# Head norms of the first projection with tokens on partitions, identity products at three places, and twelve modulation tiles dealt out anew

## The chip, the cores and the metric

The kernel runs on one core of one Trainium2 chip. The time is the device time of one execution in microseconds, and a version's time is the median of its runs. The core has a matrix engine (TensorE, PE in the profile; its weight loads are PEld), a vector engine (VectorE, DVE), a scalar engine for table functions (ScalarE, ACT), GpSimd (POOL) and SyncE (SP), on whose queue all the loads spoken of here are issued. Each engine runs its own instructions in order and waits for the others at semaphores. TensorE's clock has two levels, 1.2 and 2.4 GHz; the granted clock is given as a share of the upper one.

## The reference, cut to what matters

Two blocks follow one another on 512 tokens of width 1024. The change touches the first one, and the part of the second one's modulation that is computed beside it.

```python
def hybrid_layer(x, ...):
    proj = rms_norm(x, norm_gain) @ w_in          # 16 groups of columns
    q_n, kc, vc, ks, vs, kw, vw, gate, z_n, q_d, k_d, v_d, qi, ki, wi, z_d = split(proj)
    # heads of 64: q_n and q_d have 8 each, ks, kw and k_d have 2 each
    qn = rope(rms_norm(heads(q_n), nsa_q_gain)); ks_r, kw_r, qd, kd alike
    qi_r, ki_r = rope(qi), rope(ki)               # no norm
    kc_cmp = compress(heads(kc), ...)             # silu(blocks @ w1 + b1) @ w2, then norm and rope
    vc_cmp = compress(heads(vc), ...)
    o_nsa = (g0 * compressed + g1 * selected + g2 * window) * silu(z_n)   # g = sigmoid(gate)
    o_dsa = sparse_attention(qd, kd, v_d, scores of qi_r, ki_r, wi) * silu(z_d)
    return x + concat(o_nsa, o_dsa) @ w_out

def second_block(h, c, ctx, c_ctx, w_ada, b_ada, ...):
    m = silu(c) @ w_ada + b_ada                   # modulation: scale, shift and gate of every half step
    mc = silu(c_ctx) @ w_ada + b_ada
    ...                                           # two layers of ffn, mixer, ffn
```

A head norm is `y * rsqrt(mean(y*y over the 64 of the head) + eps) * gain`.

## The kernel before, in words

The program is a sequence of blocks; in each, every engine has its own list of instructions, in the order in which the code issues them. The blocks that the change touches come first in the program. Line numbers are those of the kernel before.

**load_first** (L543) loads x, normalizes it by rows and turns it: TensorE transposes 32 tiles (L591) once VectorE has scaled them, ScalarE and VectorE split the result into a high and a low part (`x.hi`, `x.lo`). The products of the big stages are made of three single-pass products each (high by high, low by high, high by low).

**project_first** (L621) computes the 16 column groups in 14 steps, `FIRST_STEPS = "cccrcrcrcrccrr"`. A step c makes two tiles [128 columns x 512 tokens] with columns on partitions (L811): two heads a tile. A step r makes up to 256 columns with tokens on partitions (L821), token tile after token tile. Weights go through a ring of two slots: SP loads, ScalarE rounds (`w_hi`, L717), VectorE subtracts (`w_lo`, L798). Of the 16 column tiles, 11 have a head norm (`normed`), 14 are rotated (`rotated`). A normed tile goes so: ScalarE squares it out of its PSUM bank (L712); TensorE multiplies the squares by a 128x128 matrix with 1/64 in two diagonal blocks (L829, `mean`), in full precision and in the middle of the next step's products, so that each element of [128 x 512] holds its head's mean; ScalarE takes the root (L721); VectorE takes the reciprocal over 128x512 (L768) and multiplies bank, gain and reciprocal into `X` (L769). This counts `drained`, for which TensorE waits two steps later, since the bank is used again. SP then swaps halves of heads by DMA, GpSimd rotates (L736 to L740), ScalarE stacks the result into `Q` or `KK` (L697 to L703), and VectorE splits off the low part.

**compress** (L849) gathers blocks of keys and values (VectorE L1012 to L1025), runs the small hidden layer (`hidden(0)` for keys, `hidden(1)` for values, L923 and L925) and lays the twelve score products of the indexer (`score(n)`, L911 and L912) beside them: four before hidden(0), eight inside it. ScalarE takes the relu of each score (L984). After hidden(0) ScalarE loads the table of Silu, applies it to the hidden rows (L970) and to the conditions c and c_ctx (L1814), and four tiles of the modulation follow on VectorE.

**AdaShare** (L1791) computes modulation tiles beside other work. A tile is 512 KB of `w_ada`, loaded into one of two buffers, and two passes on VectorE with a sum (L1833), one for each condition. A list gives the number of tiles at each unit of the host block; `finish` adds the biases.

**attend_first** (L1094) runs 16 units of attention. For each unit TensorE makes rows of scores, VectorE takes row maxima (L1368) and rounds of the top-k (L1375, L1376), TensorE makes turned scores (L1200 to L1203), ScalarE exponentiates, TensorE weighs the values (L1215) and turns them back (L1224), VectorE scales (L1386 to L1399), and GpSimd adds into the output after multiplying with silu(z). Gates and silu(z) are made by ScalarE at the head of this block. The share of modulation tiles comes after everything else of a unit on VectorE: `[0] * 13 + [3, 4, 5]`, thus twelve tiles at units 13, 14, 15, and then `share.finish`.

**first_out** (L1942) turns the output (turn_rows L1713, transposes L1733) and multiplies by `w_out` in four steps (project_cols L1603, L1696). `Refill` brings x and ctx back turned, twelve transposes (L1924) ahead of the products of each step.

`keep_warm(n, bank)` (L137) issues n products of the identity by itself into a bank that nobody reads.

## Time and profile before

| | |
|---|---|
| median of 3 runs | 3269.59 us (3269.38 to 3279.17) |
| profiled execution | 3269.76 us, span 3267.7 us |
| TensorE busy | 3117.8 us, 95% of the span, mean granted clock .977 |
| VectorE, ScalarE, GpSimd busy | 1790.9 (55%), 861.8 (26%), 128.9 us (4%) |
| load | 0 to 26.2 us of the span |
| first projection | 26.2 to 222.3 us |
| compress | 222.3 to 274.5 us |
| attend_first | 274.5 to 473.3 us |
| first_out up to the next stage's first product | 473.3 to 541 us |
| the rest (second block) | 541 to 3267.7 us |

Of the views, the windows give the busy time of each engine in a stretch and the clock granted there; the waits say which engine's work ended an idle stretch of TensorE; the groups give the mean duration of like instructions; the timeline gives each instruction with the idle time ahead of it and what ended that. A product in full precision appears as two records.

### The profile page before, as it was taken

The page shows a single profiled execution, that of the slowest core. Times are in us where ns is not written, and L with a number is a line of the kernel's source. Part 1 is how long each engine was busy: PE and PEld are TensorE (multiplying, and loading weights), DVE is VectorE, ACT ScalarE, POOL GpSimd, SP SyncE. Part 2 cuts the span into 40 slices and gives each one's busy share as a digit, 9 for nine tenths or more (in the row PEclk, how much of TensorE's full clock was granted, in tenths as well). Part 3 has the DMA queues.
Part 4 walks back from the last instruction along what each step waited for, and adds up shares of the span by engine and source line. Part 5 has one row for each costly group of instructions (what it writes and reads, how often), then busy time and mean ns, then how long its engine had stood idle before and what let it go on. Part 6 is the DMA issues. An engine that isn't in the chain of part 4 may idle for free. (4 is left out here: it accounts for less than half of the span.)

```text
span 3267.7 us, 42119 instructions
## 1 busy us (share of the span) xinstructions
PE 3117.8 (95%) x17734; PEld 2633.7 (81%) x17734; DVE 1790.9 (55%) x2561; ACT 861.8 (26%) x1056; POOL 128.9 (4%) x99
## 2 busy tenths in 40 slices
PE   7889969999999999899999999999999999899999
PEld 6765548888888886688888888888888877698997
DVE  4656775655646646635444434755636555553434
ACT  3324534211212323223112123211212323142222
POOL 2331310000000000000000000000000000000000
PEclk9987889999999999999999999999999999999999
DMA  4341033443433220213333212442424220233331
GB/s 130 89 128 52 1 97 97 129 129 103 133 93 115 77 82 15 67 54 103 97 96 97 84 54 62 128 138 81 141 65 127 60 71 14 81 91 93 97 90 55
DMA packets 339409, 287.24 MB, mean 88 GB/s; under 512 B 12498, under 2 KB 314836, under 8 KB 338260
## 3 DMA queue, kind: packets, MB, share of 16 engines
q1 hardware_dynamic: 339284, 285.53, 29.5%
q8 instruction: 84, 1.38, 0.2%
q14 instruction: 41, 0.34, 0.0%
HBM read 279.72 MB, written 2.10 MB: 86 GB/s over the span
## 5 line engine op out<-in xcount | busy, mean ns | idle before, releaser
L2160 PE MATMUL PS<-x_hi_f,w_lo 128*128 128x258 f32 (+2 forms) x2560 | 622.3, 324 | 0.0
L2160 PE MATMUL PS<-x_lo_f,w_hi 128*128 128x258 f32 (+2 forms) x2560 | 622.0, 324 | 0.0
L2160 PE MATMUL PS<-x_hi_f,w_hi 128*128 128x258 f32 (+2 forms) x2560 | 620.8, 323 | 0.8 <-DVE w_lo L2208 0.8
L2160 PEld LDWEIGHTS PS<-x_hi_f,w_hi 128*128 128x128 f32 x2560 | 395.3, 189 | 43.9 <-issue 1.5
L2160 PEld LDWEIGHTS PS<-x_hi_f,w_lo 128*128 128x128 f32 x2560 | 395.3, 189 | 42.0
L2160 PEld LDWEIGHTS PS<-x_lo_f,w_hi 128*128 128x128 f32 x2560 | 393.2, 189 | 40.5
L2175 ACT ACTIVATE w_hi<-w_raw 128x2048 fp32r<-128x2048 f32 x131 | 250.0, 1908 | 498.5 <-PE PS L2160 486.9
L2160 PE MATMUL PS<-hid_hi_f,w_hi 128*128 128x512 f32 x1232 | 341.7, 347 | 0.9 <-DVE hid_lo_f L2228 0.9
L2160 PE MATMUL PS<-hid_hi_f,w_lo 128*128 128x512 f32 x1232 | 341.3, 347 | 0.0
L2160 PE MATMUL PS<-hid_lo_f,w_hi 128*128 128x512 f32 x1232 | 339.0, 345 | 0.0
L2186 ACT ACTIVATE silu_a_f<-silu_a_f,shift_out_f 128x512 f32<-128x512 f32 (+1 forms) x154 | 90.2, 626 | 928.5 <-DVE silu_a_f L2219 928.5
L2208 DVE TENSOR_TENSOR w_lo<-w_raw,w_hi 128x2048 fp32r<-128x2048 f32 x131 | 299.7, 2287 | 35.5 <-ACT w_hi L2175 35.4
L1833 DVE SCALAR_TENSOR_TENSOR sq_f<-sq_f,ada_s 128x1024 f32<-128x1024 f32 x256 | 313.0, 1223 | 9.1
L2235 DVE SCALAR_TENSOR_TENSOR hT<-PS,mod,hT 128x512 f32<-128x512 f32 (+1 forms) x168 | 95.8, 630 | 357.6 <-PE PS L2160 357.6
L2218 DVE COPY shift_out_f<-PS 128x4 f32<-128x4 f32 x88 | 14.3, 162 | 442.9 <-PE PS L2160 439.1
L2160 PEld LDWEIGHTS PS<-hid_hi_f,w_hi 128*128 128x128 f32 x1232 | 195.7, 188 | 33.1 <-DVE hid_lo_f L2228 2.3
L2160 PEld LDWEIGHTS PS<-hid_lo_f,w_hi 128*128 128x128 f32 x1232 | 195.0, 188 | 31.9
L2160 PEld LDWEIGHTS PS<-hid_hi_f,w_lo 128*128 128x128 f32 x1232 | 196.3, 188 | 28.8
L2228 DVE TENSOR_TENSOR hid_lo_f<-hid_f_f,hid_hi_f 128x768 fp32r<-128x768 f32 (+1 forms) x88 | 78.5, 892 | 83.4 <-ACT hid_hi_f L2189 83.4
L2224 DVE SCALAR_TENSOR_TENSOR hid_f_f<-hid_f_f,shift_out_f,silu_a_f 128x512 f32<-128x512 f32 (+1 forms) x154 | 92.4, 635 | 26.1 <-ACT silu_a_f L2186 26.1
L2189 ACT ACTIVATE hid_hi_f<-hid_f_f 128x768 f32 (+3 forms) x88 | 69.8, 793 | 106.2 <-DVE hid_f_f L2224 106.2
L139 PEld LDWEIGHTS PS<-ident 128*128 128x128 f32 x576 | 70.0, 197 | 19.8 <-issue 19.1
(348 smaller groups left out, 4316.5 us busy)
## 6 DMA issues: line engine op xcount, KB each, us to landing
w_raw<-in_w_ffn_dram SPq DMA_DIRECT2D x240, 512.0 KB, 5.1
sq_f<-in_w_ada_dram SPq DMA_DIRECT2D x128, 512.0 KB, 3.5
w_raw<-in_w_in_dram SPq DMA_DIRECT2D x46, 512.0 KB, 5.0
w_raw<-in_w_out_dram SPq DMA_DIRECT2D x24, 512.0 KB, 5.3
w_raw<-in_w_ffn_dram SPq DMA_DIRECT2D x32, 384.0 KB, 3.9
ada_room<-in_w_ada_dram SPq DMA_DIRECT2D x16, 512.0 KB, 3.5
ada_s<-in_conditions_dram SPq DMA_DIRECT2D x4, 1024.0 KB, 5.4
hT<-hT SPq DMA_DIRECT2D x56, 64.0 KB, 2.0
```

The lines of the kernel that those rows point to most:

```text
L139: self.nc.tensor.matmul(self.PS[:, bank, 0:P], self.ident[:], self.ident[:], start=True, stop=True)
L1833: dot = nc.vector.scalar_tensor_tensor(self.product, self.bufs[n % ada.SLOTS], 1.0, self.s[:, v], ALU.mult, ALU.mult, accum_out=ada.c.mod[ ...
L2160: last = nc.tensor.matmul(c.PS[:, 4 * q + 2 * w + m, 0:e - a], wt, xt[:, a:e], start=first, stop=end)
L2175: nc.scalar.activation(ring.hi[:, q, :], ring.raw[:, q, :], ACT.Copy).then_inc(ring.rounded, 1)
L2186: last = nc.scalar.activation(sa[:, q, a:e], sa[:, q, a:e], ACT.Silu, bias=cc[:, q, 0, v:v + 1])
L2189: nc.scalar.activation(hid_hi[:, 2 * i + k, :], hf[:, q, :], ACT.Copy).then_inc(h_rounded.sem, 1)
L2208: nc.vector.tensor_tensor(ring.lo[:, q, :], ring.raw[:, q, :], ring.hi[:, q, :].bitcast(F32), ALU.subtract).then_inc(ring.split, 1)
L2218: nc.vector.tensor_copy(cc[:, q], c.PS[:, 4 * q + 1:4 * q + 4:2, n_tok - cut:n_tok - cut + n_sh])
L2224: last = nc.vector.scalar_tensor_tensor(hf[:, q, a:e], hf[:, q, a:e], cc[:, q, 1, v:v + 1], sa[:, q, a:e], ALU.add, ALU.mult)
L2228: nc.vector.tensor_tensor(hid_lo[:, 2 * i + k, :], hf[:, q, :], hid_hi[:, 2 * i + k, :].bitcast(F32), ALU.subtract).then_inc(h_split.sem, 1)
L2235: last = nc.vector.scalar_tensor_tensor(c.hT[:, d, a:e], res(q, w)[:, a:e], gate[:, d:d + 1], c.hT[:, d, a:e], ALU.mult, ALU.add)
```

## The change

1. **Load.** 22 identity products on TensorE ahead of the first transpose.
2. **Head norms.** `mean` becomes a 128x2 matrix. Of a tile's squares [128 columns x 512 tokens] each 128x128 block is now the stationary operand and `mean` the moving one: four products give [128 tokens x 2 heads] each, with tokens on partitions, in one bank of 128x8. Root (ScalarE) and reciprocal (VectorE) run over 128x8. ScalarE then widens each value over the 64 columns of its head (a copy with broadcast, 128x512), and four products with the identity as moving operand (`spread_out`) bring this back to columns on partitions. VectorE multiplies bank by gain into `X` early (`apply_gain`) and `X` by the spread bank at the end. Means stand after the second of eight k tiles (or the first of four token tiles), the spread after the fifth (or the third). ScalarE's stacking moves behind the norm's instructions.
3. **Compress.** Ten identity products between the first four scores and hidden(0); gates (Sigmoid) ahead of the relus and Silu of z after four of them, moved here from attend_first; a memset on GpSimd clears only the padding.
4. **attend_first.** Ten identity products before the first rows; the modulation tiles are now at units 9, 10, 12, 13 (one each), 14 and 15 (two each); `share.finish` goes.
5. **first_out.** A share of its own: four modulation tiles, one a step, with the load of the conditions, their Silu and the `finish`. The transposes of the first refill move from the head of step 0 into turn_rows, behind the last split.

On VectorE in project_first, the step with two normed key tiles, before (`w_lo` is the split of the ring's weights, `hT` here is the room of `X` and the squares):

```order
L798 TENSOR_TENSOR w_lo<-w_raw,w_hi 128x2048
L768 RECIPROCAL hT<-hT 128x512
L769 SCALAR_TENSOR_TENSOR hT<-PS,rot_gains,hT 128x512
L768 RECIPROCAL hT<-hT 128x512
L769 SCALAR_TENSOR_TENSOR hT<-PS,rot_gains,hT 128x512
L798 TENSOR_TENSOR w_lo<-w_raw,w_hi 128x2048
```

The same place of the changed kernel (`rot_rms` holds the 128x8 values):

```order
L783 RECIPROCAL rot_rms<-rot_rms 128x8 x2
L816 TENSOR_TENSOR w_lo<-w_raw,w_hi 128x2048
L788 TENSOR_SCALAR hT<-PS,rot_gains 128x512 x2
L776 TENSOR_TENSOR hT<-hT,PS 128x512 x2
L816 TENSOR_TENSOR w_lo<-w_raw,w_hi 128x2048
```

The wide reciprocals are gone from between the weight splits, a small one stands ahead of the split, and two multiplications a tile stand behind it.

On TensorE in compress, from the last of the four early scores into hidden(0), before:

```order
L911 MATMUL PS<-KK,Q 128x256
L912 MATMUL PS<-KL,Q 128x256
L923 MATMUL PS<-cmp_b_27,ones 64x256
L925 MATMUL PS<-w_raw,hT 64x256 x2
L911 MATMUL PS<-KK,Q 128x384
```

and in the changed kernel:

```order
L944 MATMUL PS<-KK,Q 128x256
L945 MATMUL PS<-KL,Q 128x256
L139 MATMUL PS<-ident 128x128 x10
L956 MATMUL PS<-cmp_b_29,ones 64x256
L958 MATMUL PS<-w_raw,hT 64x256 x2
L944 MATMUL PS<-KK,Q 128x384
```

Ten identity products came in between; the rest stands as it did.

On VectorE at the end of attend_first (units 12 to 15 and the hand-over), before; two rows of L1833 are one tile:

```order
L1386 RECIPROCAL co<-PS 128x8
L1399 TENSOR_TENSOR o_tmp<-PS,co 128x256 x2
L1833 SCALAR_TENSOR_TENSOR ada_room,mod<-ada_room,ada_s 128x1024 x6
L1386 RECIPROCAL co<-PS 128x8
L1399 TENSOR_TENSOR o_tmp<-PS,co 128x256 x2
L1833 SCALAR_TENSOR_TENSOR ada_room,mod<-ada_room,ada_s 128x1024 x8
L1386 RECIPROCAL co<-PS 128x8
L1399 TENSOR_TENSOR o_tmp<-PS,co 128x256 x2
L1833 SCALAR_TENSOR_TENSOR ada_room,mod<-ada_room,ada_s 128x1024 x10
L1386 RECIPROCAL co<-PS 128x8
L1399 TENSOR_TENSOR o_tmp<-PS,co 128x256 x2
L1850 TENSOR_TENSOR mod<-mod,b_ada 128x8 x4
```

and in the changed kernel:

```order
L1879 SCALAR_TENSOR_TENSOR ada_room,mod<-ada_room,ada_s 128x1024 x2
L1419 RECIPROCAL co<-PS 128x8
L1430 TENSOR_TENSOR o_tmp<-PS,co 128x256 x2
L1879 SCALAR_TENSOR_TENSOR ada_room,mod<-ada_room,ada_s 128x1024 x2
L1419 RECIPROCAL co<-PS 128x8
L1430 TENSOR_TENSOR o_tmp<-PS,co 128x256 x2
L1879 SCALAR_TENSOR_TENSOR ada_room,mod<-ada_room,ada_s 128x1024 x4
L1419 RECIPROCAL co<-PS 128x8
L1430 TENSOR_TENSOR o_tmp<-PS,co 128x256 x2
L1879 SCALAR_TENSOR_TENSOR ada_room,mod<-ada_room,ada_s 128x1024 x4
L1419 RECIPROCAL co<-PS 128x8
L1430 TENSOR_TENSOR o_tmp<-PS,co 128x256 x2
```

Twelve tiles at the last three units became five, with one more at unit 12; two others stand earlier, each directly ahead of a unit's row maxima, and the biases (L1850) moved into first_out.

The diff, cut to its core:

```diff
 load_first, tensor
+                c.keep_warm(22, 7)
                 for n in range(2 * QT):
...
 project_first
-    mean = sb("rot_mean", [P, P])
+    mean = sb("rot_mean", [P, 2])
+    rms = sb("rot_rms", [P, 4, QT, 2])
...
 scalar
                 for n in tiles(i - 2, normed):
-                    if n - 2 in rotated:
-                        act.wait_ge(ring.drained, s0 + at_step(n - 2) + 3)
+                    if n - 2 in normed:
+                        act.wait_ge(spread, normed.index(n - 2) + 1)
                     nc.scalar.activation(sq[:, n % 2, :], col_bank(s, n % 2), ACT.Square).then_inc(squared, 1)
...
-                stack(i - 3)
                 for n in tiles(i - 2, normed):
                     act.wait_ge(summed, normed.index(n) + 1)
-                    nc.scalar.activation(sq[:, n % 2, :], mean_bank(n), ACT.Sqrt, bias=c.eps[:]).then_inc(rooted, 1)
+                    nc.scalar.activation(rms[:, n % 4], mean_bank(n)[:, 0:2 * QT].rearrange("p (t h) -> p t h", h=2), ACT.Sqrt, bias=c.eps[:]).then_inc(rooted, 1)
+                for n in tiles(i - 2, normed):
+                    act.wait_ge(inverted, normed.index(n) + 1)
+                    nc.scalar.activation(sq[:, n % 2, :].rearrange("p (t h d) -> p (t h) d", t=QT, h=2),
+                                         rms[:, n % 4].rearrange("p t h -> p (t h)")[:, :, None].to_broadcast([P, 2 * QT, HD]), ACT.Copy).then_inc(widened, 1)
+                stack(i - 3)
...
 vector, evac
-                            dve.wait_ge(rooted, g + 1)
-                            ch.link(nc.vector.reciprocal(sq[:, n % 2, :], sq[:, n % 2, :]))
-                            last = nc.vector.scalar_tensor_tensor(X[:, q], col_bank(s, n % 2), gains[:, g:g + 1], sq[:, n % 2, :],
-                                                                  ALU.mult, ALU.mult)
+                            dve.wait_ge(spread, g + 1)
+                            dve.wait_ge(scaled, g + 1)
+                            last = nc.vector.tensor_tensor(X[:, q], X[:, q], mean_bank(n), ALU.mult)
...
+            def invert(i):
+                for n in tiles(i, normed):
+                    g = normed.index(n)
+                    dve.wait_ge(rooted, g + 1)
+                    nc.vector.reciprocal(rms[:, n % 4], rms[:, n % 4]).then_inc(inverted, 1)
...
+            def apply_gain(i):
+                for n in tiles(i, normed):
+                    g = normed.index(n)
+                    nc.vector.tensor_scalar(X[:, n % 4], col_bank(s0 + i, n % 2), gains[:, g:g + 1], None, ALU.mult).then_inc(scaled, 1)
...
+                invert(i - 2)
...
+                apply_gain(i - 2)
                 if 0 <= i - 2 < n_steps:
                     evac(i - 2)
...
 tensor
-                    nc.tensor.matmul(mean_bank(n), mean[:], sq[:, n % 2, :], start=True, stop=True).then_inc(summed, 1)
+                    for t in range(QT):
+                        last = nc.tensor.matmul(mean_bank(n)[:, 2 * t:2 * t + 2], sq[:, n % 2, t * P:(t + 1) * P], mean[:], start=True, stop=True)
+                    last.then_inc(summed, 1)
+            def spread_out(i):
+                for n in tiles(i, normed):
+                    pe.wait_ge(widened, normed.index(n) + 1)
+                    for t in range(QT):
+                        last = nc.tensor.matmul(mean_bank(n)[:, t * P:(t + 1) * P], sq[:, n % 2, t * P:(t + 1) * P], c.ident[:],
+                                                start=True, stop=True)
+                    last.then_inc(spread, 1)
...
-                        if k == 3:
+                        if k == 1:
                             means(i - 1)
+                        if k == 4:
+                            spread_out(i - 1)
...
-                        if t == 1:
+                        if t == 0:
                             means(i - 1)
+                        if t == 2:
+                            spread_out(i - 1)
...
 compress, tensor
                 for n in range(4):
                     score(n)
+                c.keep_warm(10, 5)
...
 scalar
+                nc.scalar.activation(gates[:], rows[:, :, ROFF["gate"]:ROFF["gate"] + 3 * HEADS], ACT.Sigmoid)
...
+                    if 5 <= n < 5 + QT:
+                        z = rows[:, n - 5, ROFF["z_n"]:ROFF["z_n"] + D]
+                        nc.scalar.activation(z, z, ACT.Silu)
...
 gpsimd
-                nc.gpsimd.memset(G, 0.0).then_inc(zeroed, 1)
+                nc.gpsimd.memset(G[:, :, :, :, N_CMP:CMP_PAD], 0.0).then_inc(zeroed, 1)
...
 attend_first, tensor
+            c.keep_warm(10, 4)
             pe.wait_ge(rounded, 1)
...
 scalar
-            nc.scalar.activation(gates[:], rows[:, :, ROFF["gate"]:ROFF["gate"] + 3 * HEADS], ACT.Sigmoid).then_inc(gated, 1)
...
 vector
             finish(n_units - 1)
-            share.finish(dve, ch)
...
 project_cols, sync, scalar, vector
+                if share:
+                    share.load(sp, i)
...
+                if share and i == 1:
+                    share.silu(act)
...
                 if i >= 1:
                     evac(i - 1)
+                if share:
+                    share.vector(dve, ch, i - 1)
...
+            if share:
+                share.vector(dve, ch, len(steps) - 1)
+                share.finish(dve, ch)
             evac(len(steps) - 1)
...
 tensor
-                if refill:
+                if refill and i >= 1:
                     refill.tensor(pe, i, s0 + i)
...
 turn_rows, sync, tensor
+            if share:
+                share.load_conditions(sp)
+                for i in range(2):
+                    share.load(sp, i)
...
+            if refill:
+                pe.wait_ge(split.sem, b[split] + len(items))
+                refill.tensor(pe, 0, c.step)
...
 first_block
-            rest = AdaShare(c.ada, s_c, bufs, room[:, 2], [0] * 13 + [3, 4, 5], [(0, 0), (0, 1)], share)
+            rest = AdaShare(c.ada, s_c, bufs, room[:, 2], [0] * 9 + [1, 1, 0, 1, 1, 2, 2], (), share)
...
 first_out
+        s_c, room = sb("ada_s", [P, 2, D]), sb("ada_room", [P, 3, D])
+        share = AdaShare(c.ada, s_c, [room[:, 0], room[:, 1]], room[:, 2], [1] * 4, [(0, 0), (0, 1)])
```

## Rows read from the trace of the kernel before

**Rows 1.** Busy time by stretch: stretch, length, busy of PE, PEld, DVE, ACT, POOL, PEclk.
```profile
60.00:222.00 162.00, 141.16 (x839) 124.04 (x838) 102.47 (x84) 52.37 (x65) 63.99 (x41) 0.94 0.33 90
102.06:107.00 4.94, 4.94 (x12) 3.88 (x13) 3.22 (x9) 0.00 (x0) 4.39 (x2) 0.50 0.34 84
222.00:275.00 53.00, 42.57 (x119) 19.41 (x117) 28.77 (x58) 16.63 (x31) 2.55 (x3) 0.64 0.35 111
235.00:240.00 5.00, 5.00 (x11) 2.32 (x11) 1.31 (x3) 1.05 (x3) 0.00 (x0) 0.50 1.03 345
600.00:700.00 100.00, 100.00 (x571) 87.71 (x570) 66.87 (x94) 22.73 (x23) 0.00 (x0) 1.00 0.44 137
```

**Rows 2.** Waits of TensorE from 26 to 225 us: engine, output, line, releaser: sum, times, longest.
```profile
PE PS L811 <- DVE hT L769: 10.8, 4, 4.7
PE PS L821 <- DVE hT L769: 10.1, 2, 7.3
```

**Rows 3.** Groups of instructions, 26 to 225 us: shapes, count | busy, mean ns | idle before.
```profile
L768 DVE RECIPROCAL hT<-hT 128x512 f32<-128x512 f32 x11 | 36.8, 3348 | 15.4 <-ACT hT L721 15.4
...
L769 DVE SCALAR_TENSOR_TENSOR hT<-PS,rot_gains,hT 128x512 f32<-128x512 f32 x11 | 8.3, 751 | 0.4
...
L717 ACT ACTIVATE w_hi<-w_raw 128x2048 fp32r<-128x2048 f32 x12 | 22.9, 1912 | 37.3 <-PE PS L811 19.7 <-PE PS L821 14.8 <-PEq L554 2.7
...
L712 ACT ACTIVATE hT<-PS 128x512 f32<-128x512 f32 x11 | 6.0, 596 | 18.3 <-PE PS L811 10.7 <-DVE hT L769 7.5
...
L829 PE MATMUL PS<-hT,rot_mean 128*128 128x512 f32 x22 | 10.5, 594 | 0.0
```

**Rows 4.** Timeline, attend_first and its end: start, us, engine, line, operation [idle before <-releaser].
```profile
404.08 0.44 PE L1155 MATMUL PS<-KK,Q 128*128 128x384 f32 x1 [2.31 <-DVE row_max L1368]
...
457.62 0.71 PE L1224 MATMUL PS<-ident,o_turned 66*128 66x66 f32 x8 [0.68 <-ACT o_turned L1281]
...
469.48 1.23 DVE L1833 SCALAR_TENSOR_TENSOR ada_room<-ada_room,ada_s 128x1024 f32<-128x1024 f32 x1
...
471.70 1.28 POOL L1335 TENSOR_TENSOR hT<-o_tmp,first_rows 128x512 f32<-128x512 f32 x1 [14.73 <-DVE o_tmp L1399]
...
473.80 6.54 PE L1733 MATMUL PS<-ident,hT 128*128 128x128 f32 x32 [15.47 <-PEq L1136]
```

**Rows 5.** Timeline of TensorE: first transposes of the load, and one step's start in the projection.
```profile
10.63 1.76 PE L591 MATMUL PS<-ident,hT 128*128 128x128 f32 x7 [10.63 <-DVE hT L610]
...
102.06 0.76 PE L811 MATMUL PS<-x_hi_b,w_hi 128*128 128x512 f32 x1 [4.68 <-DVE hT L769]
```

**Rows 6.** Timeline of TensorE in attend_first: the first rows, and like products later.
```profile
275.33 1.89 PE L1155 MATMUL PS<-KKc,Q 128*128 128x32 f32 x8 [5.18 <-ACT cmp_neg_r L1285]
...
293.74 1.06 PE L1155 MATMUL PS<-KKc,Q 128*128 128x32 f32 x8
```

**Rows 7.** Timeline of compress: TensorE's hidden(0) and hidden(1), ScalarE and VectorE behind it.
```profile
228.94 1.11 PE L923 MATMUL PS<-cmp_b,ones 1*64 1x256 f32 x2 [2.13 <-DVE hT L1025]
...
256.94 4.46 PE L925 MATMUL PS<-cmp_w,hT 128*64 128x256 f32 x10
...
264.47 2.80 PE L925 MATMUL PS<-cmp_w,hT 128*64 128x256 f32 x12
...
256.62 1.28 ACT L970 ACT_TABLE_LOAD   x1
...
258.20 1.90 ACT L1814 ACTIVATE ada_s<-ada_s 128x2048 f32<-128x2048 f32 x1
...
260.13 1.23 DVE L1833 SCALAR_TENSOR_TENSOR ada_room<-ada_room,ada_s 128x1024 f32<-128x1024 f32 x1 [2.74 <-ACT ada_s L1814]
```

**Rows 8.** Group of the modulation's passes on VectorE, 382 to 474 us.
```profile
L1833 DVE SCALAR_TENSOR_TENSOR ada_room<-ada_room,ada_s 128x1024 f32<-128x1024 f32 x24 | 32.7, 1362 | 5.3 <-DMA ada_room<-in_w_ada_dram 4.4
```

**Rows 9.** Timeline of TensorE at the start of first_out's products.
```profile
485.60 2.79 PE L1924 MATMUL PS<-ident,refill 128*128 128x128 f32 x12 [5.26 <-PEq L1720]
488.05 0.78 PE L1696 MATMUL PS<-x_hi_mixT,w_hi 128*128 128x512 f32 x1
```

33 lines of the change are left out of this document (14 added, 19 removed).

## The prediction

> **What bounds the kernel now.** I read the windows by stage first. From 600 to 700 us TensorE is busy for 100.00 of 100 us at full clock [rows 1], and the page's line of 40 slices shows the like up to the end. Nothing after the first output projection is edited, so I take everything behind it as unchanged and look only at the first 541 us. There TensorE is still what the other engines feed, but it stands still or runs at half clock: in 60 to 222 us (eleven of the fourteen steps of the first projection) it is busy for 141.16 of 162 us at a mean clock of .94; in 222 to 275 us (compress) for 42.57 of 53 us at .64 [rows 1]. Then I read who ends the waits. In the projection six waits, 10.8 and 10.1 us in sum, end on VectorE line 769, the scaling of a head-normed tile [rows 2], and the reader should see on the VectorE groups why: a RECIPROCAL over 128x512 takes 3348 ns, eleven of them 36.8 us [rows 3]. In attend_first the end is set by VectorE too: its last modulation tile starts at 469.48, long after TensorE's last product at 457.62, and TensorE then idles 15.47 us [rows 4].
>
> The sum is made against the profiled execution, 3269.76 us, whose span is 3267.70; the median of the three runs, 3269.59, is the same for this purpose.
>
> **Load block.** 22 identity products are put ahead of the transposes. The first transpose starts at 10.63 us after as long an idle time [rows 5]; 44 records at the half-clock price, 2 x 112 ns (below), are 9.9 us from the start of the engine's work, so they end about when the transposes could start anyway. The stage is paced by the norm on the other engines. I take 0, between -1 (a raised clock at the first steps) and +0.5.
>
> **Projection.** Removed: the waits, 162 - 141.16 = 20.8 us. With them goes the half clock that follows a gap: from 102.06, behind a gap of 4.68 us, TensorE is busy for 4.94 us without a pause at a clock of .50 [rows 1, 5]. In total 162 us at .94 lack 9.7 us of full clock; some 1.6 of it lie inside the gaps, which leaves 8.1. Also removed are eleven mean products over 512 columns: 22 records, 10.5 us busy [rows 3], of which about 1 us is modelled tail under the next product; I take 9.4.
> Added on TensorE: per tile four products with two columns and four identity products, as the order shows 8 a pair of tiles and kind; each product is two records, like the 22 records of the eleven old ones. So 11 x 16 = 176 records. The trace has no such product. The nearest are eight records of 32 columns in 1.06 us, 132 ns each with the tail of the last, 112 ns without some .16 of tail; eight of 66 columns took .71, 89 ns; at half clock eight of 32 columns took 1.89, 236 ns [rows 4, 6]. Price 112 ns, ends 89 and 236: 19.7 us, from 15.7 to 41.5. Sum: -20.8 - 8.1 - 9.4 + 19.7 = **-18.6**, between -22.6 and +3.2.
> That no wait is left has to be earned. The chain of a pair of tiles now runs inside one step: squares 2 x 596 ns, rounding of the next weights 1912 ns [rows 3], means 16 records or 1.8 us, root and reciprocal over 128x8 (priced at under .3 each, a small part of 128x512), two broadcasts at about 600 ns like the squares, the spread once TensorE is through three of four token tiles, two multiplications at no more than 751 ns [rows 3]. From the step's start this is some 12 to 13 us. A step of the eleven holds (141.16 - 8.1 - 9.4) / 11 = 11.2 us of products and with the 3.6 new ones 14.8. Two microseconds are the cover. Queued behind the new waits are, on ScalarE, the stacking of the tile before and the next squares, and on VectorE the weight split, which now stands behind the small reciprocal; both had slack because VectorE loses 11 x (3348 - 751) ns, 28.6 us. TensorE itself now waits in order at the spread; the broadcasts are due at about 6 us and the spread is reached at 7 or later.
>
> **Compress.** TensorE idles 2.13 us before hidden(0) at 228.94 [rows 7], and its clock then stays at 1.2 GHz: .50 in 235 to 240 us although it is busy for 5.00 of 5 [rows 1]. From 228.94 to 256.94 are 28.0 us of products; ten records then take 4.46, while at full clock twelve take 2.80 [rows 7]. Ten identity products now fill the gap. If the clock is full by hidden(0): -14.0, and -2.1 for the ten records (2.33 at full). The identity products cost 20 records, 2.2 us, or 4.5 at half clock, less the 2.13 they fill: +0.1 to +2.4; I take +1.5. ScalarE gets the gates and four Silu passes between the relus: two table loads (1.28 each as at 256.62) and some 4 us of work (2048 columns took 1.90 [rows 7], so 1024 about .95), while it loses the load at 256.62. I let the joint lie 1.8 us later for this. All behind follows: the Silu for the conditions and the tiles that wait for it at 260.13 [rows 7]. The memset that shrinks is on GpSimd, off this path. **-12.8**, between -14.5 and the case without clock below.
>
> **Start of attend_first.** Ten more identity products start with the block. The first rows start at 275.33, 5.18 us after the last product, and run at half clock (1.89 against 1.06 us for the same eight) [rows 6]. At half clock the products end some 3.3 us after 275.33; about 2.7 of that comes back since the first 6 us of rows run at full clock. **+0.6**, from -1 to +2. The gates and z passes, gone from here, were not waited for.
>
> **The tiles of the modulation.** Twelve tiles, 24 passes at 1362 ns [rows 8], stood at units 13, 14 and 15 as 3, 4 and 5. Eight now stand at units 9, 10, 12, 13, 14 (two) and 15 (two), four in first_out. Behind TensorE's last record (457.62 + .71 = 458.3) the last finish can run at once; it started at 470.7, after the pass at 469.48: -12.4. GpSimd's addition (471.70, 1.28 us) and the turn at 473.80 [rows 4] follow at the same distance. What is paid: a tile is 2.7 us, and at unit 10 it stands just ahead of the maxima for which TensorE already waits 2.31 us (404.08) [rows 4], so it counts in full; at unit 9 the top-k rounds ahead of it have some slack and I take .6. Together +3.3, from 0 to +5.4. **-9.1**. The tiles at 12 and 13 lie in VectorE's waits for TensorE. In first_out one tile a step meets a VectorE that has little to do; the loads on SP's queue (conditions, two tiles) stand behind the refill's and before the weights of step 2, with some microseconds to spare. If that cover is gone, a step waits 2 or 3 us.
>
> **First refill.** Its twelve transposes stood ahead of the first product, 485.60 to 488.05 [rows 9]; they move into a stretch in which TensorE waits for the splits. -2.45, less a little for a colder clock: **-1.9**, from -2.5 to +2.
>
> **Sum:** 0 - 18.6 - 12.8 + 0.6 - 9.1 - 1.9 = -41.8, thus **3228.0 us**.
>
> **The rivals.** (1) The clock in compress stays at 1.2 GHz. For it: .50 over windows in which TensorE had no idle time at all [rows 1], so a full queue alone does not raise it there. Against it: it rose behind ten products in a row with no score between them (256.94), and ten identity products are such a row [rows 7]. Then compress gives +0.8 (the identity products and ScalarE's work, nothing back): 3241.6 us. 0.13.
> The Trainium skill ("TensorE: Matmul & The Clock Gate", Part 1) says that the throttled clock is the default and that activity releases it while idleness brings it back; by this rule the compress products of before should have been released soon, and the window at .50 with 5.00 of 5 us busy does not agree. By the rule this rival would vanish; by the row it stands.
> (2) Every new record pays the half-clock price of 236 ns, since the weights of each product are new and little streams behind them: +21.8, 3249.8 us. For it: no product in the trace is as short. Against: 66 columns took 89 ns. 0.07.
> (3) Both tiles at units 9 and 10 count in full and each gap lowers the clock for some microseconds: +6, 3234 us. 0.06.
> (4) The waits remain, because VectorE's line 769 is only the last to come and GpSimd's rotation or the stacking stands right behind it: -20.8 and -8.1 do not come, 3256.9 us. Against: all six waits name it, and behind it VectorE goes on without waiting. 0.03.
> (5) Slower: TensorE is held at the spread. The spread stands in TensorE's order, so a late broadcast (ScalarE behind a late rounding, VectorE's reciprocal behind the splits of the step before) stops all products, not only the tile's. Six steps carry normed tiles; to eat 41.8 us each must stall for 7 us, which means broadcasts at 14 us after the step's start instead of 6. At 10 us a stall it is 60 - 41.8 = +18, 3288 us. Against: the work on both engines falls. 0.02.
>
> **How the numbers follow.** Forecast 0.69, rivals .13, .07, .06, .03, .02. The range takes in the low ends of the projection (-4 more), compress and the tiles (-3.3 and -1.7), down to 3216 with the small ones, and above the clock's case and the dear products, up to 3250. A difference under 0.3% (9.8 us) cannot be told from none: faster than that are all but (5) and a part of (4) with other terms failing: 0.94 faster, 0.04 within, 0.02 slower.
>
> **What would show it.** Right: no wait of TensorE on VectorE in the projection, a mean clock near 1.00 there, an end near 203 us instead of 222; in compress a clock of 1.00 through hidden(0) and some 13 us less; the turn of first_out within 4 us of TensorE's last product. Wrong: waits at the spread's line, 16 records of a pair above 2.5 us, .50 behind the ten products, new gaps before the maxima of units 9 and 10, or any change behind the first output projection.

## The result, and the profile after

The changed kernel takes 3239.51 us in the median of its runs (3237.15 to 3242.63), the kernel before 3269.49 beside it: a ratio of 0.9902, 95% interval 0.9881 to 0.9923. Faster, as forecast, by 30.0 us where 41.8 were forecast; the time lies in the range (3216 to 3250) and 11.5 us above the predicted one. The profiled execution took 3237.15 us with a span of 3235.2.

The stages, each from the start of one instruction to that of the next, with the forecast of the same stretch (the delay by the ten products of attend_first falls into the stretch before its first rows, what they give back into the one behind):

| stretch | before, us | after, us | difference | forecast |
|---|---|---|---|---|
| start to the projection's first product | 26.19 | 25.86 | -0.3 | 0 |
| to the first score of compress | 198.09 | 181.26 | -16.8 | -18.6 |
| to the first rows of attend_first | 51.05 | 43.96 | -7.1 | -12.8 + 3.3 |
| to its last product | 182.29 | 184.20 | +1.9 | -2.7 + 3.3 |
| to the turn of first_out | 16.18 | 3.44 | -12.7 | -12.4 |
| to the second block's first product | 67.44 | 65.63 | -1.8 | -1.9 |
| to the end | 2726.4 | 2730.9 | +4.4 | 0 |

These are the instructions between which the table counts, for the changed kernel, and some between them (timeline of TensorE: start, us, line, operation, [idle before <-releaser]):

```profile
25.86 0.77 PE L830 MATMUL PS<-x_hi_b,w_hi 128*128 128x512 f32 x1 [5.23 <-PEq L554]
...
207.12 0.36 PE L944 MATMUL PS<-KK,Q 128*128 128x256 f32 x1 [1.79 <-PEq L666]
...
210.39 4.63 PE L139 MATMUL PS<-ident 128*128 128x128 f32 x20
214.95 0.70 PE L956 MATMUL PS<-cmp_b,ones 1*64 1x256 f32 x2
...
230.61 2.37 PE L958 MATMUL PS<-cmp_w,hT 128*64 128x256 f32 x10
...
246.82 4.61 PE L139 MATMUL PS<-ident 128*128 128x128 f32 x20 [4.44 <-PEq L916]
251.08 1.87 PE L1192 MATMUL PS<-KKc,Q 128*128 128x32 f32 x8
...
380.22 0.69 PE L1192 MATMUL PS<-KK,Q 128*128 128x384 f32 x1 [6.11 <-DVE row_max L1401]
...
435.28 0.72 PE L1261 MATMUL PS<-ident,o_turned 66*128 66x66 f32 x8 [0.68 <-ACT o_turned L1319]
438.72 6.16 PE L1776 MATMUL PS<-ident,hT 128*128 128x128 f32 x32 [2.73 <-PEq L1173]
...
504.35 0.59 PE L2179 MATMUL PS<-x_hi_f,w_hi 128*128 128x512 f32 x2 [0.77 <-DVE x_lo_f L2076]
```

and three of the kernel before that were not shown:

```profile
26.19 0.77 PE L811 MATMUL PS<-x_hi_b,w_hi 128*128 128x512 f32 x1 [5.23 <-PEq L554]
...
224.28 0.35 PE L911 MATMUL PS<-KK,Q 128*128 128x256 f32 x1 [1.78 <-PEq L663]
...
541.24 0.59 PE L2130 MATMUL PS<-x_hi_f,w_hi 128*128 128x512 f32 x2 [0.77 <-DVE x_lo_f L2027]
```

Busy time by stretch in the changed kernel (columns as in [rows 1], then the busy share of the DMA engines and GB/s): the projection, the place behind its third group of short products, compress up to the rows, hidden(0), attend_first, and a part of the second block; then the projection of the kernel before:

```profile
25.86:207.12 181.26, 179.38 (x1136) 163.19 (x1137) 85.82 (x107) 58.89 (x80) 70.29 (x45) 0.98 0.37 103
117.00:119.00 2.00, 2.00 (x12) 2.00 (x11) 2.00 (x2) 0.37 (x1) 0.00 (x0) 0.50 0.00 0
207.12:251.08 43.96, 37.19 (x155) 23.26 (x155) 25.73 (x53) 22.93 (x39) 0.91 (x3) 0.82 0.48 155
217.00:230.00 13.00, 13.00 (x44) 5.98 (x43) 5.50 (x9) 8.60 (x12) 0.00 (x0) 1.00 0.67 232
251.08:435.77 184.69, 167.25 (x709) 99.41 (x709) 140.74 (x306) 85.15 (x147) 59.93 (x47) 0.91 0.10 30
600.00:700.00 100.00, 100.00 (x571) 87.70 (x570) 57.89 (x79) 17.09 (x15) 0.00 (x0) 1.00 0.41 127
```

```profile
26.19:224.28 198.09, 175.46 (x983) 152.25 (x983) 113.31 (x96) 58.02 (x69) 70.17 (x45) 0.95 0.35 94
```

TensorE's waits from 26 to 206 us, against [rows 2], are one line, the start:

```profile
PE PS L830 <- PEq L554: 5.2, 1, 5.2
```

Groups of the new norms, 20 to 260 us on TensorE and 26 to 207 us on VectorE, against [rows 3]:

```profile
L856 PE MATMUL PS<-ident,hT 128*128 128x128 f32 x88 | 10.8, 275 | 0.0
L849 PE MATMUL PS<-rot_mean,hT 128*128 128x2 f32 x88 | 10.3, 247 | 0.1
...
L783 DVE RECIPROCAL rot_rms<-rot_rms 128x8 f32<-128x8 f32 x11 | 2.1, 203 | 25.3 <-ACT rot_rms L723 25.3
```

So the waits are gone, hidden(0) runs at full clock where the kernel before stood at .50 [rows 1], and the end of attend_first is short. What is missing against the forecast lies mainly in three places: half clock in the projection, compress, and the second block, whose code did not change; a smaller part is a longer wait in attend_first.

### The profile page after: what moved, and what is told of

Same layout as the page of the kernel before. It is cut to its first block and busy times, and to the rows that moved or that the text cites. A ratio compares the mean times of both kernels' runs of the same rounds, so it can differ in the third digit from the quotient of the medians.

```text
span 3235.2 us, 42618 instructions
## 1 busy us (share of the span) xinstructions
PE 3123.0 (97%) x17972; PEld 2653.9 (82%) x17972; DVE 1763.7 (55%) x2572; ACT 862.3 (27%) x1067; POOL 132.8 (4%) x99
## 5 line engine op out<-in xcount | busy, mean ns | idle before, releaser
L139 PE MATMUL PS<-ident 128*128 128x128 f32 x660 | 87.3, 291 | 21.5 <-PEq L1656 6.0
L139 PEld LDWEIGHTS PS<-ident 128*128 128x128 f32 x660 | 84.1, 205 | 27.7 <-issue 27.0
```

What stands on the lines that cost most here:

```text
L139: self.nc.tensor.matmul(self.PS[:, bank, 0:P], self.ident[:], self.ident[:], start=True, stop=True)
```

## The experiments

Each time is the median of the runs; the kernel before ran beside each at 3269.5 to 3270.1 us (3267.1 beside the last two).

**The norms alone, both ways.** First the changed kernel with the old norms (`project_first` and the 128x128 matrix of the kernel before):

```diff
-    mean = sb("rot_mean", [P, 2])
+    mean = sb("rot_mean", [P, P])
...
-                            last = nc.vector.tensor_tensor(X[:, q], X[:, q], mean_bank(n), ALU.mult)
+                            ch.link(nc.vector.reciprocal(sq[:, n % 2, :], sq[:, n % 2, :]))
```

> The changed kernel with the head norms of the projection put back as they were (wide mean products, wide reciprocal on VectorE); all else as changed. My theory, that the norms were worth about 17 us (the six waits on VectorE, some 21 us, and the half clock behind them, against 21 us of new short products): 3254 to 3260 us, the first score of compress near 224 us instead of 207, the six waits of the projection back at 10 and 10 us. Rival, that the waits went for another reason (the load's identity products, another order of the loads): the time stays within 4 us of the changed kernel.

3253.55 us, ratio to the kernel before 0.9953 (0.9937 to 0.9970), half a microsecond under the expected range. The waits are back, and the projection takes 197.83 us (waits of TensorE, 26 to 224 us):

```profile
PE PS L812 <- DVE hT L770: 11.5, 4, 4.7
PE PS L822 <- DVE hT L770: 10.0, 2, 7.1
```

Then the kernel before with the new norms and nothing else, the same diff the other way:

> The kernel before with the new head norms alone (project_first and the 128x2 matrix of the changed kernel, nothing else). My theory, that the norms are worth 16 to 18 us by themselves: the projection takes 180 to 187 us from first product to first score instead of 198 (the spread for one or two falls of the clock behind the short products), compress and attend_first as before, 3250 to 3258 us. Rival, that they need the other parts (a warm clock from the load, the freed ScalarE of compress): under 10 us.

3251.62 us, 0.9949 (0.9930 to 0.9969). First product to first score: 180.94 us. The norms are worth 14 to 18 us in either company, and need no other part of the change. The rivals fall.

**The ten products of compress.**

```diff
                 for n in range(4):
                     score(n)
-                c.keep_warm(10, 5)
                 hidden(0, beside_keys)
```

> The changed kernel without the ten identity products between the scores and hidden(0) in compress. My theory, that these products are what raises the clock there: hidden(0) runs at .50 throughout, 27 us instead of 15, less the 4.6 us that the products themselves take at half clock; in sum 6 to 10 us slower, 3243 to 3250 us. Rival, that the clock comes back by itself once hidden(0) runs, since the relus and loads are earlier: 2 to 4 us faster than the changed kernel, 3235 us.

3251.45 us, 0.9950 (0.9934 to 0.9967), 11.9 above the changed kernel, somewhat more than expected. The first score to the first rows takes 55.22 us instead of 43.96. TensorE is busy without a pause and stays at half clock:

```profile
215.00:235.00 20.00, 20.00 (x38) 8.16 (x39) 6.08 (x11) 8.35 (x12) 0.00 (x0) 0.50 0.46 157
```

With the ten products the like stretch, 217 to 230 us of the changed kernel, is at 1.00. They are what raises the clock there. Without them the stretch is 4.2 us longer than the 51.05 of the kernel before; 3.5 of these lie between compress's last product and the rows (8.70 us against 5.18), where the ten products of attend_first still stand.

**The tiles of units 9 and 10.**

```diff
-            rest = AdaShare(c.ada, s_c, bufs, room[:, 2], [0] * 9 + [1, 1, 0, 1, 1, 2, 2], (), share)
+            rest = AdaShare(c.ada, s_c, bufs, room[:, 2], [0] * 12 + [1, 1, 3, 3], (), share)
```

> The changed kernel with the modulation tiles of units 9 and 10 moved to units 14 and 15 (three each there). My theory, that the tile ahead of the maxima of unit 10 adds about 4 us to TensorE's wait (6.1 us instead of 2.3) and that VectorE has room at the end: TensorE's last product of attend_first comes 3 to 5 us earlier and the wait before the maxima is 2 to 3 us again; 3234 to 3237 us. Rival, that the tail then grows by what is saved (the last units' tiles end after TensorE's last product): no difference, 3239 us.

3229.65 us, 0.9878 (0.9862 to 0.9895): 9.9 below the changed kernel, more than the 3 to 5 us expected. The waits of TensorE for the row maxima in attend_first, of the changed kernel and of this one:

```profile
PE PS L1192 <- DVE row_max L1401: 7.3, 3, 6.1
```

```profile
PE PS L1192 <- DVE row_max L1401: 3.3, 4, 2.3
```

Of these 4.0 us, 3.8 are one wait, ahead of the maxima of unit 10 (6.11 us in the changed kernel, 2.32 here). The tile there took 1.89 and 1.93 us for its passes. GpSimd worked beside both (VectorE and GpSimd of the changed kernel):

```profile
375.82 1.89 DVE L1879 SCALAR_TENSOR_TENSOR ada_room<-ada_room,ada_s 128x1024 f32<-128x1024 f32 x1
...
377.75 1.93 DVE L1879 SCALAR_TENSOR_TENSOR ada_room<-ada_room,ada_s 128x1024 f32<-128x1024 f32 x1
...
375.59 3.01 POOL L1353 TENSOR_TENSOR qr<-row_max_t,neg_eye 4x512 fp32r<-4x512 f32 x2 [4.66 <-issue]
```

In the profiles of all versions these passes take 1.20 to 1.23 us where GpSimd has nothing to do beside them, and each of the 80 that take more than 1.3 us has a GpSimd instruction beside it. So a tile at a unit where GpSimd works is dearer. Another 58 with GpSimd beside them stay at 1.2 us; what tells the two apart is open.

The tail does not grow: TensorE stands idle for 2.73 us ahead of the turn in both. The rival falls. The run with the new norms alone keeps the twelve tiles of the kernel before, and there 15.5 us still lie between the start of TensorE's last products and the turn, as in the kernel before (16.18); so the short end does not come from the norms. The tiles' new places and the biases that moved with them were not tried apart.

The two profiled executions are only 4.3 us apart, not 9.9. Beside the waits, attend_first gained 2.4 us and first_out 3.3, and there the clock differs: attend_first is at .93 here, .91 there, and first_out's turn and first products take 9.95 us instead of 11.63. Against that the projection took 186.68 us in this profile, 5.4 more than in the changed kernel, of which more below, and the second block 1.7 more. How the 9.9 us of the medians divide is not shown.

**Holding the clock between the blocks.**

```diff
 project_first, end of TensorE's list
+            c.keep_warm(8, 4)
 compress, end of TensorE's list
                 output(1, 5)
+                c.keep_warm(20, 0)
 attend_first
-            c.keep_warm(10, 4)
```

> The changed kernel with eight identity products added at the end of TensorE's list in the projection and twenty at the end of its list in compress, in the idle time there, and without the ten at the head of attend_first. Theory: these idle stretches (1.8 and 4.4 us) are why the clock is at .50 for the ten products in compress (4.6 instead of 2.2 us) and for the first rows of attend_first, and the ten in attend_first stand on the path (the rows start 4.8 us behind the last product on VectorE instead of 1.3); with the clock held, hidden(0) starts 2 to 3 us earlier and the rows 3 to 4 us earlier: 3232 to 3235 us. Rival, that the clock falls all the same or that the added products themselves delay the hand-over between the blocks: 3238 to 3242 us.

3234.85 us, 0.9890 (0.9873 to 0.9906). Half of it came: the ten products in compress take 2.50 us now, hidden(0) starts 5.75 us behind the first score instead of 7.83. But the twenty are forty records, and the clock had fallen before them, behind a pause of 1.96 us:

```profile
240.99 7.06 PE L139 MATMUL PS<-ident 128*128 128x128 f32 x40
```

They end 3.7 us after VectorE's last instruction of the block (244.37), and the rows, counted from hidden(0), start as before (35.97 us behind it, 36.13 in the changed kernel). Twenty were too many.

**Short products in a row.**

```diff
-                        if k == 1:
-                            means(i - 1)
+                        if k in (1, 2):
+                            means(i - 1, k - 1)
...
-                        if t == 0:
-                            means(i - 1)
+                        if t in (0, 1):
+                            means(i - 1, t)
```

> The changed kernel with the two-column products of a pair of tiles apart: the first tile's eight records after the second k tile (or the first token tile), the second tile's one k tile (or token tile) later. My theory, that the sixteen short records in a row, 1.8 us in which little streams through the array, are what lets the clock fall at 116 us in the changed kernel although TensorE does not pause: no stretch at .50 inside the projection, its length from the first product to the first score 179 to 180 us instead of 181.3, the time 1 to 3 us below the changed kernel's. Rival, that the fall is tied to the short gap of a quarter us before them or that it comes anyway: the same 181 us with a stretch at .50; if the later means make the spread late, a wait of TensorE on ScalarE at the spread.

3237.31 us, 0.9900 (0.9884 to 0.9917), within the spread of the changed kernel's runs. The profile says more: the projection takes 179.62 us, with no stretch at .50 once the clock is up. Windows of the projection, first of this kernel, then of three with sixteen records in a row: the one with the late tiles (two rows), the one with the norms alone, and the one without the load's products (below):

```profile
60.00:205.00 145.00, 143.75 (x997) 133.61 (x996) 75.01 (x99) 53.22 (x76) 60.75 (x41) 1.00 0.37 101
```

```profile
60.00:211.00 151.00, 150.26 (x997) 140.19 (x995) 75.56 (x97) 53.25 (x76) 64.84 (x41) 0.95 0.35 97
89.00:103.00 14.00, 14.00 (x68) 14.00 (x68) 4.53 (x6) 2.49 (x5) 0.00 (x0) 0.51 0.01 2
```

```profile
60.00:206.00 146.00, 145.21 (x997) 135.10 (x995) 75.79 (x97) 53.24 (x76) 62.73 (x41) 0.99 0.37 100
```

```profile
91.50:101.00 9.50, 9.50 (x46) 9.50 (x46) 2.96 (x4) 0.00 (x0) 0.00 (x0) 0.50 0.00 0
```

In 14.00 of 14.00 and 9.50 of 9.50 us TensorE is busy, and the clock is at .50. All seven profiles with sixteen in a row have such a stretch at or just behind one of their five groups of sixteen (in two of the seven the first, in five the second), with no pause of more than 0.1 us in the 25 us ahead of it; the three with eight and eight have none. Why it is one group and not the others is open.

```diff
                     for t in range(QT):
+                        last = nc.tensor.matmul(mean_bank(n)[:, 2 * t:2 * t + 2], sq[:, n % 2, t * P:(t + 1) * P], mean[:], start=True, stop=True)
                         last = nc.tensor.matmul(mean_bank(n)[:, 2 * t:2 * t + 2], sq[:, n % 2, t * P:(t + 1) * P], mean[:], start=True, stop=True)
```

> The changed kernel with each two-column product issued twice (the second overwrites the first with the same values): 88 records more. If a record costs what the changed kernel's trace shows (117 ns) and nothing else happens: 10.3 us more in the projection, 3249 to 3251 us. If the cheap price (89 ns): 7.8. My theory, that a row of such records also lets the clock fall: 32 in a row at each of five pairs, so most pairs now have a stretch at .50 behind them, each worth 1.7 us or more: 14 to 22 us more in the projection, 3254 to 3261 us.

3261.03 us, 0.9980 (0.9967 to 0.9993): 21.5 above the changed kernel, the projection at 206.42 us, 25.2 more, above even the 14 to 22 expected.

```profile
60.00:231.00 171.00, 170.53 (x1084) 159.68 (x1082) 74.42 (x96) 53.42 (x76) 60.06 (x41) 0.89 0.32 86
```

171 us at .89 lack 18.8 us of full clock, against 146 at .99, 1.5, in the run with the norms alone; the changed kernel's own 60 to 206 us are at .99 too. That leaves 25.2 - 17.3 = 7.9 us for 88 records, some 90 ns each (an estimate; the clock's mean is rounded, so this is good to a microsecond). So the records are cheap, and the clock behind them is dear: twice as many in a row cost more in clock than in themselves.

**When the second block begins.** Its 15610 records are the same in all kernels.

```diff
                 if refill and i >= 1:
                     refill.tensor(pe, i, s0 + i)
+                if refill and i == 3:
+                    pe.wait_ge(refill.moved, 9)
+                    c.keep_warm(5, 1)
```

> The changed kernel with five identity products (ten records, 1.1 us) on TensorE's path ahead of the last step of first_out, so that the second block begins 1.1 us later against the clock's steps. In the changed kernel and in the three runs that share its first_out the second block takes 2730.9 to 2731.1 us from its first product, in the kernel before 2726.4, with the same instructions, and the trace shows more stretches at .50 (39 against 29 us). My theory, that this is a matter of when it begins: 2726 to 2727 us for the second block, the whole 2 to 4 us faster than the changed kernel although work is added. Rival, that something in the change itself (memory places, a load) makes the second block longer: 2731 us again, the whole 1.1 us slower.

3237.82 us, 0.9902 (0.9886 to 0.9919), the profiled execution 3234.16. The second block in the kernel before, the changed one, and this one:

```profile
541.24:3267.60 2726.36, 2662.44 (x15610) 2303.71 (x15610) 1463.11 (x2034) 655.80 (x744) 0.00 (x0) 0.99 0.30 89
```

```profile
504.35:3235.20 2730.85, 2666.04 (x15610) 2305.78 (x15610) 1463.34 (x2034) 654.34 (x743) 0.00 (x0) 0.99 0.30 88
```

```profile
505.12:3231.60 2726.48, 2662.71 (x15610) 2303.69 (x15610) 1463.15 (x2034) 654.36 (x743) 0.00 (x0) 0.99 0.30 89
```

The second block came out as expected, within 0.1 us of the kernel before; the median is 1.7 us below the changed kernel's, where 2 to 4 were expected, and the profiled execution is the fastest of its four (3234.16 to 3239.74). Where the time goes can be seen in one place, about 800 us into the block, in the kernel before and the changed one: the same 70 records, busy 23.27 and 24.99 us.

```profile
1340.00:1365.00 25.00, 23.27 (x70) 12.87 (x69) 20.29 (x24) 1.96 (x4) 0.00 (x0) 1.00 0.23 91
```

```profile
1303.10:1330.10 27.00, 24.99 (x70) 13.46 (x70) 20.32 (x24) 1.96 (x4) 0.00 (x0) 0.94 0.22 85
```

**The load, and the kernel before once more.** The changed kernel without `c.keep_warm(22, 7)`, then the kernel before in another profiled execution:

> The changed kernel without the 22 identity products ahead of the load's transposes. My theory, that they hide in an idle stretch and gain next to nothing: the first product of the projection starts at 25.9 to 26.3 us against 25.9 in the changed kernel, the transposes run at half clock either way or not, and the whole is within the spread of the changed kernel's runs (3237 to 3243 us). Rival, that they make the transposes of the load faster: the first product a microsecond or more later than 25.9.

3239.43 us in its one run, within the spread. The first product starts at 26.34 us, .5 later, which is nearer to the first theory: the versions with the 22 products start it at 25.2 to 26.0 us, those without at 26.2 to 26.4. Its second block took 2727.5 us although it has the changed kernel's first_out.

> The kernel before, profiled once more on another day of the same study: what of its stages changes with no change in the code. My theory, that the begin of the first stage against the clock's steps is what differs between executions: the idle time of TensorE in each stage the same within half a microsecond, the busy time at .50 in the projection, in attend_first and in the second block different by up to 10 us each; the second block 2726 to 2732 us. Rival, that the kernel before has one fixed place: 2726.4 us for the second block again and the same stretches at .50.

3270.66 us; the projection 198.90 us (198.09 before), attend_first 182.77 (182.78), the second block 2727.15. My theory falls for this kernel: its stages repeat within a microsecond. The second block's lengths in all profiles are 2726.4 to 2732.6 us with TensorE busy for 2662.4 to 2666.7. Of the 4.4 us between the changed kernel and the one before, 3.6 are busy time in the same records and 0.8 idle time; where the place above shows it, the clock is lower. That it is none of the change's work is shown by the version with five products more, which has all of the change and takes 2726.5 us. What decides it is not shown: with the changed kernel's first_out the block also took 2727.5 us, and three versions that begin it within 0.1 us of each other (504.27 to 504.37 us) took 2730.9 to 2732.3.

**Together.** The late tiles, the short products apart, eight products at the end of the projection and eight (not twenty) at the end of compress, none in attend_first:

```diff
-            rest = AdaShare(c.ada, s_c, bufs, room[:, 2], [0] * 9 + [1, 1, 0, 1, 1, 2, 2], (), share)
+            rest = AdaShare(c.ada, s_c, bufs, room[:, 2], [0] * 12 + [1, 1, 3, 3], (), share)
...
 project_first, end of TensorE's list
+            c.keep_warm(8, 4)
...
 compress, end of TensorE's list
                 output(1, 5)
+                c.keep_warm(8, 0)
...
 attend_first
-            c.keep_warm(10, 4)
```

> The changed kernel with the tiles of units 9 and 10 at 14 and 15, eight identity products at the end of the projection's list and eight (not twenty, which took 7.1 us at half clock and held the block's end back by 4 us) at the end of compress's list, none at the head of attend_first, and the two-column products apart. Theory: the rows of attend_first start 14 to 15 us behind the first modulation tile of compress instead of 18.2, the projection takes 179 to 180 us, attend_first as in the run with the late tiles (178 us): 3222 to 3228 us. Rival, that falls of the clock elsewhere in attend_first take it back: 3229 to 3234 us.

3221.95 us (3218.31 to 3227.93), 0.9855 (0.9838 to 0.9871): the best version of all. The projection takes 179.94 us, the first score to the rows 39.04 instead of 43.96, attend_first 177.37 (184.69 in the changed kernel, both to the start of the last record). The clock was not held everywhere: the ten products in compress took 3.99 us, where the run that held the clock between the blocks, with the same eight ahead of them, has 2.50. Then the same with eight products ahead of first_out's last step:

> The combined version with eight identity products (1.8 us) on TensorE's path ahead of the last step of first_out. In the combined version the second block takes 2730.1 us, in the kernel before and in the version delayed by five products 2726.4. Theory: the shift by 1.8 us brings the second block's begin to the same place against the clock's steps as there: 2726 to 2727 us for it, the whole 1 to 2 us faster than the combined version, 3219 to 3222 us. Rival, that the place found with five products was chance: 2729 to 2732 us, the whole 2 us slower.

3230.49 us, 0.9884 (0.9867 to 0.9900): slower, a miss. The second block took 2729.2, not 2726 to 2727, and the larger part is lost in attend_first, whose instructions are the same as in the combined version (the combined one, then this):

```profile
244.40:421.77 177.37, 164.03 (x708) 97.49 (x708) 138.28 (x306) 86.25 (x149) 57.19 (x47) 0.93 0.12 36
```

```profile
242.43:426.72 184.29, 171.34 (x707) 101.67 (x708) 137.82 (x306) 86.39 (x149) 57.12 (x47) 0.89 0.12 35
```

The idle time is 13.3 and 12.9 us; the busy time differs by 7.3 at .93 and .89. The eight products run behind attend_first, so they cannot have held it up; why its clock was lower in this version is open. For the second block, a delay tuned in one version did not carry to another.

## Why the prediction was right, and where its sizes were off

**Projection: the mechanism right, the half clock mis-sized.** The waits went entirely, as the two runs of the norms alone show: TensorE's idle time fell from 22.6 to 1.9 us, by the 20.8 forecast. Its busy time rose by 3.9 us where 2.2 were forecast. The term that failed is "leaves 8.1" of half clock given back: the changed projection is at .98 over 181 us, so some 4 us are lost again. By an estimate from the mean clocks and the slow first records about 9.5 us were lost in the kernel before, so 5 to 6 came back. A part of the loss is the start (the first products take 0.63 us a record, as at half clock, up to 30.7 us, in the kernel before up to 28.9), and a part is new: the fall behind the two-column products, which the prediction had only as a dear record, in rival (2). Their price was about right: the new records are busy for 21.1 us against 19.7 (120 ns each against 112), with ends that lie under the next product. What they do to the clock was missing.

**Compress: right in kind, 2.4 us short.** Rival (1), a clock that stays down, did not come, and the run without the ten products shows that it would have without them. Too small was the term for the ten products: I took +1.5, and the first score to hidden(0) went from 4.66 to 7.83 us, +3.2. The clock was down before them: behind the 1.79 us between the blocks the scores went from 0.38 to 0.58 us a record, and the ten took 4.63 us. With them at full clock not all of this comes back: in the version with the late tiles they took 2.50 us behind the same pause, and hidden(0) still began 6.55 us behind the first score, after a wait of 1.58 us for VectorE's gather:

```profile
214.65 2.50 PE L139 MATMUL PS<-ident 128*128 128x128 f32 x20
218.72 0.64 PE L956 MATMUL PS<-cmp_b,ones 1*64 1x256 f32 x2 [1.58 <-DVE hT L1063]
```

Too large was the gain of hidden(0) up to the ten like products, 12.3 us instead of 14.0: the prediction halved 28.0 us, and at full clock the stretch takes 15.6 us (15.66 here at .99, 15.59 and 15.60 in two later versions). The Trainium skill's rule ("TensorE: Matmul & The Clock Gate", Part 1) had spoken against the rival by saying that activity releases the clock; the run without the ten products, 20.00 of 20.00 us busy at .50, does not agree with it.

**Start of attend_first.** +3.05 us to the rows, forecast +3.3. The combined version shows that all of it and more can be had: 14.72 us from the first modulation tile of compress to the rows, against 18.25.

**The tiles.** The end was -12.7, forecast -12.4. The price of the tiles was +3.3, and TensorE's idle time in attend_first rose by 4.6 us: 3.8 ahead of the maxima of unit 10, where the passes were 1.9 us each and not the mean of 1.36, and 0.9 at unit 9. Its busy time fell by the 2.7 us forecast. Rival (3), +6 with a colder clock, did not come in this stage; the 9.9 us by which the late tiles are faster are near the 9.3 that it gives for the two tiles, but 4.0 of them alone are shown to be theirs. The working had "at unit 10 it counts in full" right, and yet took the sum as a gain: leaving the two tiles at the end lengthens nothing there, as that run shows.

**First refill and first_out.** -1.8 for -1.9. The tiles, loads and the finish there hide.

**The second block.** "I take everything behind it as unchanged" is the step that failed most: +4.4 us in the same instructions, 3.6 of them busy time under a lower clock. The forecast had no term for it, and named a change there as a sign of being wrong, as it did new gaps before the maxima of units 9 and 10; both came. With it and the 1.8, 2.4 and 1.3 us that the projection, compress and attend_first stayed behind, the profiled execution stands some 9 us above the sum, and the median another 2.4.

**Rivals (4) and (5)** did not occur: no wait stands behind line 769's place, and none at the spread. Rival (2) did not either, at 120 ns a record.

## What to carry to other kernels

A reciprocal over a broadcast value is worth doing on the few values that differ, even when it takes sixteen short records a tile on the busiest engine in place of two wide ones. Work that fills a wait is best put where nobody waits for the engine that does it; the last units of a stage are such a place up to the last product of the engine ahead. Identity products help where the clock would stay down behind a pause, but they belong in the pause, at the end of the list before it, and their number is to be priced at half clock: twenty in such a place took 7.06 us and held up what came next.

## What the runs showed of the hardware that was not expected

TensorE's clock fell to .50 while the engine had no pause of more than 0.1 us, at or behind sixteen two-column records in a row (1.8 us), for up to 14 us (14.00 of 14.00 us busy at .51), in seven of seven profiles, once in each; with the sixteen cut into eight and eight, a k tile apart, it fell in none of three. Doubled to 32 in a row, the projection lost some 17 us of full clock.

The same instructions took 2726.4 to 2732.6 us in the second block and 177.4 to 184.3 us in attend_first, with idle times within 3 us and 0.4 us. Where the clock falls differs between versions of one and the same stage; what decides it is open. A difference of 5 us between two versions of this kernel is therefore read from the stages, not from one time.

VectorE's instructions took longer beside some of GpSimd's. The modulation's passes were told above. In compress, VectorE's first copy of 64x512 takes 2.04 us beside a GpSimd memset of 1.81 us that starts with it, in the kernel before, and 0.45 us in the changed one, where the memset takes 0.21 (the kernel before, then the changed one):

```profile
224.24 1.81 POOL L1001 MEMSET hT<- 128x2048 f32 x1 [4.82 <-POOLq L663]
224.28 2.04 DVE L1012 COPY hT<-cmp_t 64x512 f32<-64x512 f32 x1 [0.33 <-PEq L663]
```

```profile
207.08 0.21 POOL L1039 MEMSET hT<- 128x64 f32 x1 [4.41 <-POOLq L666]
207.12 0.45 DVE L1050 COPY hT<-cmp_t 64x512 f32<-64x512 f32 x1 [0.33 <-PEq L666]
```

The prediction had called that memset off the path; hidden(0) did not start earlier for it, since VectorE's gather then waits for something else (in the run without the ten products for 1.68 us, on ScalarE).
